# Hybrid DeltaNet, Hyena and mixture-of-experts step: key products of the delta stage kept in two weight buffers and used again by the other direction

## The chip, the cores and the metric

The kernel runs on one core of a Trainium2 chip. The metric is the device time of one execution in microseconds (us), the median of several runs. All arithmetic is 32-bit floating point.

## The reference, cut to what matters

One layer is computed for 512 latent tokens and 128 context tokens. The part that the change touches is the chunked gated delta rule, which runs over the tokens in both directions, for four heads of 128 channels:

```python
decay = jnp.exp(jnp.where(incl, gc[..., :, None] - gc[..., None, :], -jnp.inf))
kb = k * beta[..., None]
lower = jnp.where(strict, jnp.einsum('bhncd,bhnsd->bhncs', kb, k) * decay, 0.0)
rhs = jnp.concatenate([v * beta[..., None], kb * jnp.exp(gc)[..., None]], -1)
sol = lax.linalg.triangular_solve(eye + lower, rhs, left_side=True, lower=True, unit_diagonal=True)
a_intra = jnp.einsum('bhncd,bhnsd->bhncs', q, k) * decay
def step(s, xs):
    v_new = ui - jnp.einsum('bhck,bhkv->bhcv', wi, s)
    o = jnp.einsum(..., qi * jnp.exp(gi), s) + jnp.einsum(..., ai, v_new)
    s = s * jnp.exp(gl) + jnp.einsum(..., ki * jnp.exp(gl - gi), v_new)
...
o_f, s_f = chunk_gated_delta(q, k, v, g[0], beta[0], s0_f)
o_b, s_b = chunk_gated_delta(rev(q), rev(k), rev(v), rev(g[1]), rev(beta[1]), s0_b)
o = o_f + rev(o_b)
```

The products of keys with keys and of keys with queries do not depend on the direction. Decay, beta and the triangular masks do. Around this stand a projection, a Hyena branch with a Fourier transform, gates, an output projection, and 16 experts.

## The kernel before, in words

The five engines each run a list of instructions of their own and meet at semaphores. The order of the program: filter and spectra, projections of the Hyena columns, of q, k and v, then the delta stage (about 320 to 504 us of the span), the projection of z, gates and output projection, router, and the experts.

**The delta stage** takes the 640 tokens as five tiles of 128 and runs in five steps (`p` = 0 to 4). In each step direction 0 and direction 1 (`r`) work on one tile each, with `TILE = ((0,1,2,3,4),(3,2,1,0,4))`: direction 0 takes the latent tiles 0, 1, 2, 3, direction 1 takes 3, 2, 1, 0, and step 4 (`PROMPT`) is the context tile for both. So a tile that one direction had in step 0 comes to the other in step 3, and one of step 1 in step 2. Direction `r` owns the PSUM banks 4r to 4r+3.

**One step**, by engine (lines are those of the code printed below and of the profile):
- VectorE writes `dLnT` = minus beta times key-key products times decay (`minus_L`, L1796), which reads the products from a PSUM bank (`key_bank`). TensorE turns it (L589).
- The triangular system is inverted by doubling, levels 1 to 6. In each of the levels 1 to 5 TensorE makes a product from `dLnT` and `dMh` for both directions (step names `W1`, `W2`, ...), ScalarE copies it out (`dW`, L1315), TensorE makes two products per direction (`MM`, `MU`), and VectorE blends these with masks into `dMh` and `dUh` (`blend`, L1827, four per level).
- Behind level 1 TensorE also makes the query-key products (`query_key`, into bank 3 of the direction), which VectorE multiplies with the decay (`dAT`, L1878, step name `AT`). Behind level 2 VectorE scales the queries (`dQG`, L1881). At level 3 (`KT_LEVEL`) TensorE turns the keys of both directions (L615); ScalarE scales the turned keys twice, by head, into `dKG` and `dKD` (L1333, eight instructions of 128 x 128 per direction, direction 0 behind the copies of level 3, direction 1 behind those of level 4).
- In the steps 0, 1 and 4 the values are turned as well (L610, L1324).
- At the end: level 6, the key-key products for the next step (`next_KK(0)` ahead of the last level's second product, `next_KK(1)` behind it), then on TensorE the products named `WT`, `V` and `OS` for both directions, between them copies of ScalarE (L1337) and VectorE (`dU` L1885 and L1889, `dVN` L1896). The outputs and states of step p are added by VectorE during level 1 of step p+1 (`outputs`, L1810, L1817).
- ScalarE's exponentials of the decays are L1287 and L1307; the decay rows come back from memory by POOL's queue (L1452).

**Weights** go through four ring slots of 2 MB (and three more places). SyncE's queue issues their loads in one fixed order, and waits ahead of each for the last reader of the slot (L439). Around the delta stage the order is: z (slot 3), `mod8` (slot 0), `ga0` (slot 1), and `gb0`, which waits for the projection of z. `mod8` is read by TensorE in the second quarter of the projection of z, `ga0` first by VectorE behind the last outputs of the delta stage (L1910). Before the change, `mod8` is issued at 282.86 us and `ga0` at 327.40 us of the span, so that slots 0 and 1 hold weights during the stage without being read.

Of the kernel before, what the change touches and what calls it, by code (L numbers as in the profile page):

```python
# [29 lines left out]
ALU = mybir.AluOpType  # L30
# [153 lines left out]
def build(nc, T, O):  # L184

    ctx = ExitStack()
    with ctx:
# [241 lines left out]
        def _(sp):  # L429
# [5 lines left out]
            for n, (s, src, before) in enumerate(loads):  # L435
                if before:
                    sp.wait_ge(sem(before[0]), before[1])
                dst = wslot(s, src.shape[1]) if len(src.shape) == 3 else slot(s)[:, 0:src.shape[1]]
                sp.dma_start(dst, src).then_inc(slot_full[s], 16)  # L439
                if n == 0:  # L440
                    sp.dma_start(h[:, 0:ST, :], T["x_sample"].rearrange("(t p) d -> p t d", p=P)).then_inc(sem("x_in"), 16)
                    sp.dma_start(h[:, ST, :], T["x_prompt"]).then_inc(sem("x_in"), 16)
                    sp.dma_start(posc, T["pos_col"]).then_inc(sem("x_in"), 16)
                    sp.dma_start(posr, T["pos_row"]).then_inc(sem("x_in"), 16)
                if n == 5:
                    sp.dma_start(ck[:, CK_FIRST:], T["const_ck"][:, CK_FIRST:]).then_inc(sem("loaded_delta"), 16)
# [71 lines left out]
        def wait_decays(engine, p, r):  # L518
            if p:
                engine.wait_ge(sem(f"decay_in{r}"), 16 * p)  # L520
            else:
                engine.wait_ge(sem(f"dn_R{r}"), 1)

# [34 lines left out]
        def delta_pe(pe, mm):  # L558
# [19 lines left out]
            for p in range(NT):  # L578
# [20 lines left out]
                for lev in range(1, LEVELS - 1):  # L599
                    for r in range(2):  # L600
                        dve(r, f"PM{lev - 1}")
                        in_halves(r, 0, 0, lambda hh, half, o: mm(o, dLnT[r][half, hh, half], dMh[r][half, hh, :])).then_inc(sem(f"dn_pe{r}"), 1)
# [31 lines left out]
                def next_KK(r):  # L634
                    pe.wait_ge(sem(f"dn_kgd{r}"), 8 * p + (4 if prompt else 8))
                    if p + 1 < PROMPT or p + 1 == PROMPT and r == 0:
                        issue_KK(p + 1, r)
# [509 lines left out]
        def _(act):  # L1147
# [141 lines left out]
            for p in range(NT):  # L1289
# [6 lines left out]
                if p == 0:  # L1296

                    act.wait_ge(sem("inv_mm"), 4)
                    for r, name in enumerate(("state_delta_fwd", "state_delta_bwd")):
                        act.dma_start(state[r], T[name].rearrange("h k v -> k h v")).then_inc(sem("state_in"), 16)  # L1300
                    for r in range(2):
                        decays(0, r)
                for r in range(2 if p < PROMPT else 0):
# [7 lines left out]
                for lev in range(1, LEVELS):  # L1311
# [5 lines left out]
                    if lev == 1 and p == 0:  # L1317
                        silu(CONV - 1)
                    for r in range(2):
# [6 lines left out]
                    if lev >= KT_LEVEL and lev < KT_LEVEL + 2:  # L1326
                        r = lev - KT_LEVEL
                        keys = bank[3 if p == PROMPT else 4 * r + 3]
                        pe_(0 if p == PROMPT else r, "KT")
                        for dst, scale in ((dKG, d_negegc), (dKD, d_edk))[p == PROMPT:]:  # L1330
                            for hh in range(HEADS):
                                x = 8 * TILE[r][p] + 4 * r + hh
                                A(dst[r][:, hh, :], keys[:, P * hh:P * hh + P], ACT.Copy, scale=scale[:, x:x + 1]) \  # L1333
                                    .then_inc(sem(f"dn_kgd{r}"), 1)
                for r in range(2 if p < PROMPT else 0):
# [106 lines left out]
        def _(pool):  # L1442
            pool.wait_ge(sem("dec"), DEC_GC)
            pool.dma_start(decay_dram.rearrange("r a c -> a r c"), decay_columns.rearrange("a (r c) -> a r c", r=2)).then_inc(sem("decay_out"), 16)
            pool.wait_ge(sem("decay_out"), 16)
# [60 lines left out]
        def _(dve):  # L1506
# [284 lines left out]
            def minus_L(p, r):  # L1791

                dve.wait_ge(sem(f"dn_D{r}"), p + 1)
                dve.wait_ge(sem("dn_KK0" if p == PROMPT else f"dn_KK{r}"), p + 1)
                for hh in range(HEADS):
                    pre_LT[r].add(V.scalar_tensor_tensor(dLnT[r][:, hh, :], key_bank(p, r)[:, P * hh:P * hh + P],  # L1796
# [54 lines left out]
            for p in range(NT):  # L1851
# [15 lines left out]
                for lev in range(1, LEVELS - 1):  # L1867
# [6 lines left out]
                    for r in range(2):  # L1874
                        t = TILE[r][p]
                        if lev == 1:
                            pe_(0 if p == PROMPT else r, "QK")
                            ds[r].add(V.tensor_tensor(dAT[r], bank4(0 if p == PROMPT else r, 3), dD[r], ALU.mult))  # L1878
# [397 lines left out]
PROMPT = NT - 1  # L2276

# [81 lines left out]
```

## Time and profile before

| | us |
|---|---|
| median of 3 runs | 1404.44 |
| lowest and highest of them | 1402.01, 1405.63 |
| the profiled execution, its own time | 1405.76 |
| its span, first to last instruction | 1403.9 |

The profile is of one execution. PE is TensorE's products and PEld its weight loads, DVE is VectorE, ACT is ScalarE, SP is SyncE, POOL is GpSimd. TensorE was granted 0.981 of its full clock over the span. A row of the timeline gives start and duration in us, engine, line, operation, what was written from what, how many instructions were merged, and in brackets how long the engine stood idle before and who released it. A 32-bit product shows as two instructions on PE, so four products of one head each are x8, and 8 products of 64 x 64 are x16; a turn by TensorE shows as one instruction. A row of busy time by stretch gives from and to, the length, then busy us and instructions of PE, PEld, DVE, ACT and POOL, the clock granted to TensorE as a share of full speed, the busy share of the DMA engines, and GB/s.

### The profile page before, as it was taken

To read this page: it belongs to the slowest core of one execution; us is meant where nothing else is said; L and a number is where in the kernel's file an instruction comes from. 1 tells how busy PE (TensorE), PEld (TensorE's weight loads), DVE (VectorE), ACT (ScalarE), POOL (GpSimd) and SP (SyncE) were. 2 spreads that over 40 slices of the span, in tenths; PEclk is the share of its full clock that TensorE was granted. 3 is DMA by queue.
4 is the path that set the end of the run, shared out by engine and by line. 5 is a ranking of instruction groups with operands and counts; after the bars stand their busy time and mean duration, and the time that the engine had idled before them with its cause. 6 is when DMAs were issued, how large, how long until landed. Compare 5 with 4: busy or idle time off the path is not lost.

```text
span 1403.9 us, 23548 instructions
## 1 busy us (share of the span) xinstructions
PE 1320.4 (94%) x10404; PEld 725.0 (52%) x10404; DVE 586.9 (42%) x1283; ACT 228.5 (16%) x464; POOL 140.6 (10%) x122
## 2 busy tenths in 40 slices
PE   6999999999999899999999968999999999999991
PEld 1455554657888865666754423344444443334430
DVE  6223235636777644534324773242322222222205
ACT  4311122235433321100100030000000000000001
POOL 0000000000000000000000000222222222213122
PEclk9999999999999999999999988999999999999996
DMA  9831214112000004210154189999999999999976
GB/s 385 375 113 36 100 78 154 60 61 93 17 18 18 2 17 192 77 60 0 60 180 165 42 344 341 405 393 399 399 403 392 400 398 401 398 400 400 414 282 159
DMA packets 32960, 302.88 MB, mean 216 GB/s; under 512 B 4401, under 2 KB 7601, under 8 KB 16348
## 3 DMA queue, kind: packets, MB, share of 16 engines
q1 hardware_dynamic: 21308, 272.51, 48.3%
q0 software_dynamic: 8432, 19.45, 5.5%
q10 hardware_dynamic: 3120, 9.44, 1.7%
q8 instruction: 82, 1.34, 0.4%
q14 instruction: 18, 0.15, 0.0%
HBM read 285.08 MB, written 17.87 MB: 216 GB/s over the span
## 4 chain that ended last, share of the span: by engine, by line
PE 58%; DVE 4%; DMA 3%; issue 0%; ACT 0%; SPq 0%; DVEq 0%
PE bank L690 57%; DMA front<-w_e_down_dram 3%; PE bank L1119 1%; DVE stats L2234 0%; DMA y_dram<-front,misc 0%; DMA front<-u_dram,misc 0%; DVE misc L2100 0%; DVE hbuf L2240 0%; DVE misc L2098 0%; DMA hbuf<-y_dram 0%; PE bank L1121 0%; DVE front L2101 0%; DVE front L1612 0%; DVE hbuf L2250 0%; DVE hbuf L2242 0%
## 5 line engine op out<-in xcount | busy, mean ns | idle before, releaser
L690 PE MATMUL bank<-front,ring 128*128 128x128 f32 (+3 forms) x1416 | 403.5, 444 | 3.4 <-ACT misc L1156 1.6
L690 PE MATMUL bank<-ring,front 128*32 128x256 f32 (+3 forms) x2640 | 350.8, 458 | 3.2 <-DVE front L2154 2.3
L690 PEld LDWEIGHTS bank<-front,ring 128*128 128x128 f32 (+1 forms) x1416 | 224.1, 190 | 183.2 <-issue 162.6
L690 PE MATMUL bank<-front 128*32 128x256 f32 (+4 forms) x3080 | 289.3, 359 | 9.4 <-DVE front L1827 4.8
L690 PEld LDWEIGHTS bank<-ring,front 128*32 128x32 f32 (+3 forms) x2640 | 152.2, 126 | 195.5 <-issue 161.6
L690 PEld LDWEIGHTS bank<-front 128*32 128x32 f32 (+3 forms) x3080 | 166.7, 136 | 119.9 <-issue 83.0
L690 PE MATMUL bank<-hbuf,front 128*32 128x256 f32 (+3 forms) x728 | 107.4, 433 | 0.4 <-DVE hbuf L1633 0.4
L1481 POOL DMA_INDIRECT y_dram<-front,misc x64 | 82.8, 1293 | 152.0 <-DVE front L2203 137.4
L2166 DVE STREAM_TRANSPOSE front<-front 32x256 f32<-32x256 f32 x180 | 78.2, 434 | 14.8 <-DMA front<-u_dram,misc 9.6
L690 PEld LDWEIGHTS bank<-hbuf,front 128*32 128x32 f32 (+2 forms) x728 | 55.8, 138 | 48.3 <-issue 32.0
L1633 DVE SCALAR_TENSOR_TENSOR front<-bank,pk,front 128x511 f32<-128x511 f32 x64 | 32.2, 545 | 101.2 <-ACT front L1216 100.6
L1827 DVE COPY_PREDICATED front<-ck,bank 128x256 f32<-128x256 uint32 (+1 forms) x120 | 52.8, 443 | 34.1 <-PE bank L690 26.2
L2197 DVE SCALAR_TENSOR_TENSOR front<-bank,misc 128x512 f32<-128x512 f32 x16 | 12.0, 750 | 103.0 <-PE bank L690 103.0
L2184 DVE TENSOR_TENSOR front<-bank,front 128x512 f32<-128x512 f32 x16 | 11.1, 691 | 105.0 <-issue 85.6
L1907 DVE TENSOR_TENSOR front<-bank,front 128x320 f32<-128x320 f32 x56 | 27.5, 491 | 65.5 <-PE bank L690 65.2
L1405 ACT ACTIVATE front<-bank 128x512 f32<-128x512 f32 x16 | 9.6, 597 | 257.6 <-PE bank L690 257.6
L1455 POOL DMA_DIRECT2D u_dram<-front x5 | 2.7, 536 | 375.1 <-DVE front L2035 375.1
L690 PE MATMUL bank<-front,misc 64*64 64x64 f32 (+1 forms) x912 | 39.0, 232 | 1.0 <-ACT misc L1315 1.0
L1411 ACT ACTIVATE front<-bank 128x256 f32<-128x256 f32 x16 | 6.1, 384 | 205.9 <-PE bank L690 205.9
L2177 DVE COPY front<-bank 128x256 f32<-128x256 f32 x16 | 6.8, 424 | 78.5 <-PE bank L1121 78.5
L1373 ACT ACTIVATE front<-front 128x320 f32<-128x320 f32 x32 | 15.0, 470 | 146.6 <-DVE front L1907 146.6
L1474 POOL DMA_INDIRECT y_dram<-front,misc x16 | 24.9, 1556 | 131.7 <-DVE front L2197 131.7
(311 smaller groups left out, 936.4 us busy)
## 6 DMA issues: line engine op xcount, KB each, us to landing
ring<-w_e_down_dram SPq DMA_DIRECT2D x18, 2048.0 KB, 27.0
ring<-w_e_gate_dram SPq DMA_DIRECT2D x16, 2048.0 KB, 26.8
ring<-w_e_up_dram SPq DMA_DIRECT2D x16, 2048.0 KB, 25.2
front<-w_e_gate_dram SPq DMA_DIRECT2D x12, 2048.0 KB, 27.1
front<-w_e_up_dram SPq DMA_DIRECT2D x12, 2048.0 KB, 26.6
ring<-w_in_dram SPq DMA_DIRECT2D x11, 2048.0 KB, 7.7
front<-w_e_down_dram SPq DMA_DIRECT2D x11, 2048.0 KB, 29.2
ring<-w_mod_dram SPq DMA_DIRECT2D x10, 2048.0 KB, 12.4
```

The source lines that it names most:

```text
L690: return pe.matmul(out, lhsT, rhs, start=(k == 0), stop=(k == n - 1))
L1119: pe.transpose(bank[6][:, P * j:P * j + P], hd[:, P * j:P * j + P], ident)
L1373: A(c[i][j], c[i][j], ACT.Sigmoid).then_inc(sem("zg"), 1)
L1405: A(sil, bank[0][:, :], ACT.Silu).then_inc(sem("sil_s"), 1)
L1474: pool.indirect_dma_start(y_halves, bass.IndirectOffsetOnAxis(ap=add_row[:, 0, e:e + 1], axis=0), ys, None, compute_op=ALU.add).then_inc(s ...
L1481: pool.indirect_dma_start(y_quarters, bass.IndirectOffsetOnAxis(ap=prompt_add[:, q, e:e + 1], axis=0), ysc[lanes, :], None, compute_op=ALU ...
L1633: cs_.add(V.scalar_tensor_tensor(out, bank[b][:, o[0] - shift:o[1] - shift], w[:, tap_:tap_ + 1], out, ALU.mult, ALU.add))
L1827: return V.copy_predicated((dMh, dUh)[which][r][part, :, :], m, data)
L1907: sums.add(V.tensor_tensor(out, a, b, ALU.add))
L2166: V.transpose(dst[32 * q:32 * q + 32, :, :], src[:, :, q, :]).then_inc(sem("x_turned"), 1)
L2184: V.tensor_tensor(hd, bank[1][:, :], sil, ALU.mult).then_inc(sem("hid_s"), 1)
L2197: V.scalar_tensor_tensor(ys, bank[7][:, :], aff[:, 0, e:e + 1], g2s, ALU.mult, ALU.mult).then_inc(sem("ys"), 1)
```

## The change

`SHARED = 2`. In the steps 0 and 1 ScalarE copies the key-key products, the query-key products and the turned keys of each tile (128 x 512 each, one per kind, tile and direction: 12 copies) into slot 0 (`KK`, `KT`) and slot 1 (`QK`) of the ring. In the steps 2 and 3 TensorE makes none of these three: VectorE and ScalarE read the copies that the other direction left. VectorE reads the copies in the steps 0 and 1 too. The loads of `mod8` and `ga0`, which would write slots 0 and 1, wait until the copies have been read in step 3. One semaphore of POOL's queue is shared with another (`decay_out` becomes part of `decay_in0`).

```diff
@@ SyncE, loads
+                if chunks[n][0] == "mod8":
+                    for r in range(2):
+                        sp.wait_ge(sem(f"dn_LT{r}"), 4 * PROMPT)
+                        sp.wait_ge(sem(f"dn_kgd{r}"), 8 * PROMPT)
+                if chunks[n][0] == "ga0":
+                    for r in range(2):
+                        sp.wait_ge(sem(f"dn_dve{r}"), DVE_N * (PROMPT - 1) + DVE["AT"])
...
+        def again(p):
+            return SHARED <= p < PROMPT
+        def kept(kind, t):
+            a = 4 * P * t + (SLOT // 2 if kind == "KT" else 0)
+            return slot(1 if kind == "QK" else 0)[:, a:a + HEADS * P]
+        def wait_kept(engine, p, r, kind):
+            engine.wait_ge(sem("kept"), kept_value(PROMPT - 1 - p, kind, 1 - r) if again(p) else kept_value(p, kind, r))
@@ TensorE
-                        in_halves(r, 0, 0, lambda hh, half, o: mm(o, dLnT[r][half, hh, half], dMh[r][half, hh, :])).then_inc(sem(f"dn_pe{r}"), 1)
+                        in_halves(r, 0, 0, lambda hh, half, o: mm(o, dLnT[r][half, hh, half], dMh[r][half, hh, :])) \
+                            .then_inc(sem(f"dn_pe{r}"), 2 if again(p) and lev in (1, KT_LEVEL) else 1)
+                        if again(p):
+                            continue
...
-                    if p + 1 < PROMPT or p + 1 == PROMPT and r == 0:
+                    if p + 1 < SHARED:
+                        pe.wait_ge(sem("kept"), kept_value(p, "KT", r))
+                    if p + 1 < SHARED or p + 1 == PROMPT and r == 0:
                         issue_KK(p + 1, r)
@@ ScalarE
+                def keep(kind, p, r, src):
+                    A(kept(kind, TILE[r][p]), src, ACT.Copy).then_inc(sem("kept"), 1)
+                def keep_keys(p):
+                    for r in range(2):
+                        act.wait_ge(sem(f"dn_KK{r}"), p + 1)
+                        keep("KK", p, r, key_bank(p, r)[:, :])
+                if p == 0:
+                    keep_keys(0)
...
+                    if lev == 1 and p < SHARED:
+                        for r in (0, 1) if p else (1, 0):
+                            pe_(r, "QK")
+                            keep("QK", p, r, bank[4 * r + 3][:, :])
...
-                        keys = bank[3 if p == PROMPT else 4 * r + 3]
-                        pe_(0 if p == PROMPT else r, "KT")
+                        keys = kept("KT", TILE[r][p]) if again(p) else bank[3 if p == PROMPT else 4 * r + 3]
+                        if again(p):
+                            wait_kept(act, p, r, "KT")
+                        else:
+                            pe_(0 if p == PROMPT else r, "KT")
+                        if p < SHARED:
+                            keep("KT", p, r, keys[:, :])
...
+                if p + 1 < SHARED:
+                    keep_keys(p + 1)
@@ VectorE
-                dve.wait_ge(sem("dn_KK0" if p == PROMPT else f"dn_KK{r}"), p + 1)
+                if p < PROMPT:
+                    wait_kept(dve, p, r, "KK")
+                else:
+                    dve.wait_ge(sem("dn_KK0"), SHARED + 1)
+                keys = kept("KK", TILE[r][p]) if p < PROMPT else key_bank(p, r)
...
-                            pe_(0 if p == PROMPT else r, "QK")
-                            ds[r].add(V.tensor_tensor(dAT[r], bank4(0 if p == PROMPT else r, 3), dD[r], ALU.mult))
+                            if p < PROMPT:
+                                wait_kept(dve, p, r, "QK")
+                                products = kept("QK", t).rearrange("p (h c) -> p h c", h=HEADS)
+                            else:
+                                pe_(0, "QK")
+                                products = bank4(0, 3)
+                            ds[r].add(V.tensor_tensor(dAT[r], products, dD[r], ALU.mult))
```

## Rows read from the trace of the kernel before

**Rows 1.** The page's chain that ended last: shares of the span by engine.
```profile
PE 58%; DVE 4%; DMA 3%; issue 0%; ACT 0%; SPq 0%; DVEq 0%
```

**Rows 2.** Busy time by stretch: delta step 2, and the experts.
```profile
400.00:436.00 36.00, 34.26 (x658) 32.12 (x657) 27.24 (x75) 12.21 (x34) 1.07 (x2) 1.00 0.06 17
...
851.00:1364.00 513.00, 509.31 (x4610) 212.43 (x4612) 146.26 (x318) 26.54 (x49) 117.25 (x89) 0.99 1.00 395
```

**Rows 3.** Timeline of step 2: blends of levels 2, 3 and 4, and between.
```profile
413.87 1.84 DVE L1827 COPY_PREDICATED front<-ck,bank 128x256 f32<-128x256 uint32 x4
...
415.61 1.28 DVE L1881 TENSOR_TENSOR front<-hbuf,front 128x512 f32<-128x512 f32 x2
415.62 0.42 PEld L615 LDWEIGHTS bank<-ck,front 128*128 128x128 f32 x4
...
418.13 1.84 DVE L1827 COPY_PREDICATED front<-ck,bank 128x256 f32<-128x256 uint32 x4 [1.24 <-PE bank L690]
...
421.16 1.84 DVE L1827 COPY_PREDICATED front<-ck,bank 128x256 f32<-128x256 uint32 x4 [1.19 <-PE bank L690]
```

**Rows 4.** Timeline: the ends of step 2 and of step 3.
```profile
427.43 0.68 PE L690 MATMUL bank<-front,misc 64*64 64x64 f32 x16
...
428.05 11.94 PE L690 MATMUL bank<-front 128*128 128x128 f32 x104
...
434.66 1.13 DVE L1896 TENSOR_SCALAR front<-bank,dec 128x128 f32<-128x128 f32 x4 [0.66 <-PE bank L690]
...
463.34 0.68 PE L690 MATMUL bank<-front,misc 64*64 64x64 f32 x16
...
470.29 1.13 DVE L1896 TENSOR_SCALAR front<-bank,dec 128x128 f32<-128x128 f32 x4 [0.66 <-PE bank L690]
```

**Rows 5.** Timeline, TensorE's weight loads in level 1 of step 2.
```profile
407.35 0.54 PEld L690 LDWEIGHTS bank<-front 64*64 64x64 f32 x16 [0.31 <-DVE front L1827]
...
409.23 0.54 PEld L690 LDWEIGHTS bank<-misc,front 64*64 64x64 f32 x16 [0.29 <-DVE front L1817]
```

**Rows 6.** Timeline of ScalarE in steps 0 and 1, with its idle time.
```profile
327.40 0.69 ACT L1215 ACTIVATE hbuf<-bank,pk 128x512 f32<-128x512 f32 x1 [5.43 <-PE bank L690]
...
355.98 0.60 ACT L1337 ACTIVATE front<-bank 128x512 f32<-128x512 f32 x1 [2.96 <-PE bank L690]
...
374.58 0.38 ACT L1315 ACTIVATE misc<-bank 128x256 f32<-128x256 f32 x1 [4.24 <-PE bank L690]
...
383.83 0.85 ACT L1315 ACTIVATE misc<-bank 128x256 f32<-128x256 f32 x2 [0.62 <-PE bank L690]
384.58 2.16 ACT L1333 ACTIVATE front<-bank,dec 128x128 f32<-128x128 f32 x8
386.87 0.85 ACT L1315 ACTIVATE misc<-bank 128x256 f32<-128x256 f32 x2
```

**Rows 7.** Groups of ScalarE instructions by form: busy us, mean ns of one.
```profile
L1307 ACT ACTIVATE front<-misc 128x512 f32<-128x512 f32 x6 | 3.8, 630 | 18.8 <-PE bank L690 18.8
...
L1307 ACT ACTIVATE front<-bank 128x512 f32<-128x512 f32 x2 | 1.1, 583 | 0.0
```

**Rows 8.** A stretch of the router (columns as Rows 2); sixteen like products in two places.
```profile
840.00:843.00 3.00, 0.85 (x4) 0.26 (x2) 2.82 (x16) 0.00 (x0) 0.00 (x0) 0.50 1.02 418
...
851.14 5.42 PE L690 MATMUL bank<-ring,front 128*64 128x512 f32 x16 [2.34 <-DVE front L2154]
...
1207.28 3.60 PE L690 MATMUL bank<-hbuf,front 128*64 128x512 f32 x16
```

**Rows 9.** Step 3's last scaled keys; first read of `ga0`; load landings (median us).
```profile
456.66 2.16 ACT L1333 ACTIVATE front<-bank,dec 128x128 f32<-128x128 f32 x8
...
508.85 0.69 DVE L1910 TENSOR_TENSOR front<-ring 128x512 f32<-128x512 f32 x1
...
ring<-w_in_dram SPq DMA_DIRECT2D x11, 2048.0 KB, 7.7
...
front<-w_mod_dram SPq DMA_DIRECT2D x2, 2048.0 KB, 29.3
```

More of the change, by code:

```diff
@@ L519, in wait_decays, with kept_value @@
             if p:
-                engine.wait_ge(sem(f"decay_in{r}"), 16 * p)
+                engine.wait_ge(sem(f"decay_in{r}"), 16 * (p + 1 - r))
             else:
                 engine.wait_ge(sem(f"dn_R{r}"), 1)
+        def again(p):
[3 more added lines that the diff above has]
+            return slot(1 if kind == "QK" else 0)[:, a:a + HEADS * P]
+        def kept_value(p, kind, r):
+            if kind == "KK":
+                return 6 * p + 1 + r
+            return 6 * p + (3 + (r if p else 1 - r) if kind == "QK" else (5, 6)[r])
+        def wait_kept(engine, p, r, kind):
+            engine.wait_ge(sem("kept"), kept_value(PROMPT - 1 - p, kind, 1 - r) if again(p) else kept_value(p, kind, r))
         def key_bank(p, r):
@@ L1443, in _ @@
             pool.wait_ge(sem("dec"), DEC_GC)
-            pool.dma_start(decay_dram.rearrange("r a c -> a r c"), decay_columns.rearrange("a (r c) -> a r c", r=2)).then_inc(sem("decay_out"), 16)
-            pool.wait_ge(sem("decay_out"), 16)
+            pool.dma_start(decay_dram.rearrange("r a c -> a r c"), decay_columns.rearrange("a (r c) -> a r c", r=2)).then_inc(sem("decay_in0"), 16)
+            pool.wait_ge(sem("decay_in0"), 16)
             for p in range(1, NT):
@@ L1793, in minus_L @@
                 dve.wait_ge(sem(f"dn_D{r}"), p + 1)
-                dve.wait_ge(sem("dn_KK0" if p == PROMPT else f"dn_KK{r}"), p + 1)
+                if p < PROMPT:
[3 more added lines that the diff above has]
+                keys = kept("KK", TILE[r][p]) if p < PROMPT else key_bank(p, r)
                 for hh in range(HEADS):
-                    pre_LT[r].add(V.scalar_tensor_tensor(dLnT[r][:, hh, :], key_bank(p, r)[:, P * hh:P * hh + P],
+                    pre_LT[r].add(V.scalar_tensor_tensor(dLnT[r][:, hh, :], keys[:, P * hh:P * hh + P],
                                                          d_negbeta[:, x(p, r, hh):x(p, r, hh) + 1], dD[r][:, hh, :], ALU.mult, ALU.mult))
@@ L2276 @@
 PROMPT = NT - 1
+SHARED = 2
 def without(table, *dropped):
```

## The prediction

> **What bounds the kernel now.** I read the chain of work that ended last first: 58% of the span is TensorE, DMA 3%, VectorE 4% [rows 1]. But this share is an average. By stretches, the experts (513 us) keep TensorE busy 509 us and the DMA engines wholly [rows 2]; they start from work behind the delta stage and their loads are issued when TensorE frees a slot, so a delta stage that is shorter by x starts all of this x earlier. What counts is the stage itself. There TensorE is busy 34.26 of the 36 us of step 2 [rows 2], which looks like its bound, yet the timeline shows that it is often only the last of three engines in a ring: product, copy by ScalarE, product, blend by VectorE, product. Without other work one turn takes 3.03 us, as from the blend of level 3 to that of level 4, 1.84 us of it the blends [rows 3]. A product that TensorE makes inside a turn costs time only where the next blend waits for it.
>
> **The change, part by part.**
>
> *Turned keys, steps 2 and 3 (a gain).* From the blends of level 2 to those of level 3 the turn takes 418.13 - 413.87 = 4.26 us, not 3.03, and VectorE's idle time before it, 1.24 us, is ended by TensorE; between stands L615 for each direction, ahead of the level's products [rows 3]. Without it the turn falls to 3.03. It can't fall lower: VectorE scales queries from 415.61 for 1.28 us, that is until 416.89, and 413.87 + 3.03 = 416.90 [rows 3]. Gain 4.26 - 3.03 = 1.23 us per step, step 3 like step 2: **-2.46**. Bounds: 0.6 per step if one of the two turns were hidden, 1.24 (all idle time).
>
> *Query-key products, steps 2 and 3 (nothing).* TensorE waits around them anyway: the level's product of direction 1 starts at 407.35 when a blend of VectorE ends, and the next one at 409.23 when VectorE's state update does [rows 5]. Their cover is VectorE's outputs of the step before; if that went, each would cost eight instructions.
>
> *Key-key products for steps 2 and 3 (a small gain).* Those of direction 0 lie ahead of a product that waits for ScalarE's last copy, so they cost nothing. Those of direction 1 head the 104 instructions that TensorE runs back to back, 11.94 us or 0.115 each, so eight are 0.92 [rows 4]. But the next product needs VectorE's copy of the inverse, so not all of it is won. Step 3's end has no such products for direction 1: from the last level's second product to VectorE's scaling for direction 1 it takes 470.29 - 463.34 = 6.95 us, step 2's takes 434.66 - 427.43 = 7.23 [rows 4]. Gain 0.28, at the ends of the steps 1 and 2: **-0.56**. Bounds 0 and 2 x 0.92.
>
> *Twelve copies by ScalarE, steps 0 and 1 (added).* The nearest row, a 128 x 512 instruction out of a bank, takes 583 ns [rows 7], and an instruction starts about 0.10 before the one ahead ends (383.83 + 0.85 = 384.68 against 384.58 [rows 6]), so it holds the engine 0.48 us. Eight copies are covered: the first key-key pair by 5.43 us in which ScalarE then waits for the projection, the second by 2.96 us idle ahead of the `WT` copy, the query-key pairs by idle time like the 4.24 us ahead of level 2 [rows 6]. Without that cover: 8 x 0.58 = 4.7 us. The copies of turned keys stand ahead of the eight scalings. At level 3 ScalarE has 0.62 us idle behind these [rows 6], which covers 0.48. At level 4 it has not: the eight end at 384.58 + 2.16 = 386.74, the next could start 0.10 earlier, level 5's copy starts at 386.87 [rows 6], slack 0.23. So 0.48 - 0.23 = 0.25 late, and level 5's products with VectorE behind them; two steps: **+0.50**. Bounds 0 and 4 x 0.58 = 2.3.
>
> *Scalings out of a weight buffer, steps 2 and 3 (changed source).* No row has a scaled 128 x 128 out of SBUF. The same exponential takes 630 ns out of SBUF and 583 out of PSUM [rows 7]: 0.047 more. If that holds per instruction, eight need 0.38 more, of which 0.23 is slack, so levels 4 and 5 are each 0.15 late, four times: **+0.59**. Bounds 0 and 4 x 0.38 = 1.5. I take the like-for-like row though its size is four times this one's. The Trainium skill (VectorE: DVE Perf Modes, section The TRN2 errata) speaks against the change here: reads from SBUF pay a fixed extra cost per instruction whatever the size, 52 cycles of 1.2 GHz for ScalarE against PSUM. By an estimate from that page it is 0.043 each and the sum about 0.1 us lower; the row agrees, at 0.047, for its size.
>
> *VectorE reading copies in place of banks (nothing).* The scaling of queries reads SBUF and takes 1.28 us for two [rows 3]; I cost the product with the decay the same out of either. Its waits for the copies fall under the cover above.
>
> *Two loads moved behind the scalings of step 3 (nothing).* SyncE's queue now waits there; queued behind `mod8` are `ga0` and then `gb0`, which waits for the projection of z in any case. The last scaling ends at 456.66 + 2.16 = 458.82; `ga0` is first read at 508.85 [rows 9], 50 us later. POOL's decay rows go through another queue and the DMA engines are 6% busy [rows 2]; a load like these lands in 7.7 us [rows 9]. POOL's shared semaphore orders as before.
>
> **Sum:** -2.46 - 0.56 + 0.50 + 0.59 = **-1.93 us**. Against the profiled execution's own 1405.76 that gives 1403.8; it lies 1.3 above the median 1404.44, within the spread of the runs, so the forecast for the median is 1404.44 - 1.93 = **1402.5**. All good bounds together: -2.48 - 1.84 = -4.3 (1400.1). All bad, with the covered copies still covered: -1.2 + 2.3 + 1.5 = +2.6 (1407.0).
>
> **Rivals.**
> 1. *TensorE is the bound of steps 2 and 3 after all*, as 34.26 busy of 36 us suggests [rows 2]. Then each removed group counts whole: per step, 2 x 0.92 key-key, 2 x 0.92 query-key and 1.2 of turns make 4.9, twice 9.8; with the added 1.09 the time is 1404.4 - 8.7 = 1395.7. Against it: the rows in which TensorE waits for VectorE [rows 5]. 6%.
> 2. *The clock falls at the start of steps 2 and 3* (slower than before). Without query-key products TensorE has only one 0.68 us group [rows 4] in the 1.88 us between two VectorE waits [rows 5]. In the router, where it was busy 0.85 of 3 us, 0.50 of the clock was granted (1.2 GHz), and sixteen products that take 3.60 elsewhere then took 5.42 [rows 8]: 1.82 us per fall. Two falls: 1402.5 + 3.6 = 1406.1; it decides as soon as both steps lose over 1 us each. Against it: step 2 held 1.00 throughout [rows 2]. The Trainium skill (TensorE: Matmul & The Clock Gate, Part 1) has the slow clock as the default that activity releases. 7%.
> 3. *The loads come late* (slower by more). If both took as long as the slowest like load, 29.3 us [rows 9], one behind the other, `ga0` would land at 458.8 + 58.6 = 517.4, 8.6 after its need: 1402.5 + 8.6 = 1411.1. It decides from 25 us per load. Against it: quiet DMA engines [rows 2]. 3%.
> 4. *The gain is given back behind the stage*, by another phase of the expert loads against TensorE, both nearly full [rows 2]: 1404.4. Against it: both start from the same products. 8%.
>
> **How the numbers follow.** A measurement of this kernel can tell about 0.3% (4.2 us) from no change. The forecast has 76%. The median's own noise, 1 to 2 us of the 3.6 us spread of the runs, and the bounds put a tenth of that under 1400.2. So faster: 6% + 7% = 13%. Slower (over 1408.7): rival 3 and 1% of accidents, 4%. The same: 83%. The range reaches from 1399.6, the good bounds with half a us of noise, to 1405.8, which takes in rival 4 and nearly half of rival 2; left out are rivals 1 and 3, the rest of 2 and some noise, under 20%.
>
> **What would show it.** Right: in steps 2 and 3 the blends of level 3 start about 3.0 us behind those of level 2, and no L615 row is there; in steps 0 and 1 the blends of level 5 come some 0.25 later than 3.03; the scalings of eight take about 2.5 us in steps 2 and 3; `WT` starts 0.3 earlier; the delta stage is about 2 us shorter, the experts as long as before. Wrong: level 1 of steps 2 and 3 becomes shorter (rival 1), a granted clock under 1.00 between 400 and 460 us (rival 2), VectorE idle at `ga0`'s first read until a DMA ends (rival 3), or a shorter stage with an unchanged end (rival 4).

## The result, and the profile after

| | before | after |
|---|---|---|
| median | 1404.44 (1402.01 to 1408.01, 17 runs) | 1406.29 (1405.05 to 1410.84, 17 runs) |
| the profiled execution, its own time | 1405.76 | 1407.47 |
| its span | 1403.9 | 1405.4 |

Times in us. The ratio is 1.002, with a 95% interval of 1.0013 to 1.0027: slower by 1.8 to 3.8 us, where 1.9 us less were forecast. In a second set of runs it was 1.0016 (1.0006 to 1.0026). The median is 0.5 above the forecast range. By the prediction's own line of 4.2 us this still counts as "the same", which it gave 83%, but that line was drawn too wide: the interval is only 1 us to either side.

Busy time by stretch, answering [rows 2] (columns as there): levels 1 and 2 of steps 2 and 3, within the first of these 410 to 414 us, and the experts.

```profile
406.00:412.00 6.00, 2.97 (x58) 2.45 (x57) 5.46 (x14) 1.13 (x3) 0.54 (x1) 0.82 0.29 75
412.00:418.00 6.00, 6.00 (x137) 5.98 (x135) 4.37 (x11) 0.77 (x2) 0.00 (x0) 0.61 0.01 3
...
410.00:414.00 4.00, 3.04 (x55) 3.02 (x56) 3.40 (x12) 0.20 (x1) 0.00 (x0) 0.50 0.01 2
...
442.00:448.00 6.00, 3.08 (x66) 2.57 (x66) 5.45 (x14) 1.17 (x3) 0.54 (x1) 0.95 0.24 74
448.00:454.00 6.00, 5.80 (x152) 5.47 (x151) 4.88 (x13) 0.77 (x2) 0.00 (x0) 0.77 0.02 4
...
851.00:1364.00 513.00, 506.59 (x4604) 211.36 (x4606) 147.19 (x323) 26.57 (x49) 117.57 (x89) 0.99 1.00 395
```

Step 2 held a clock of 1.00 [rows 2]. Now TensorE is busy only 2.97 of the 6 us in which the clock falls. From 410 to 414 us it is granted 0.50, the lower of its two levels (1.2 GHz), and from 412 to 418 it is busy all the time at 0.61, because the same products take longer. In the experts the clock and the DMA rate are as they were. The chain that ended last, answering [rows 1], is still TensorE's:

```profile
PE 55%; DMA 6%; DVE 4%; issue 0%; ACT 0%; SPq 0%; DVEq 0%
```

TensorE's weight loads in level 1 of step 2, answering [rows 5], and one of level 3:

```profile
407.20 0.54 PEld L717 LDWEIGHTS bank<-front 64*64 64x64 f32 x16 [0.87 <-DVE front L1880]
409.09 0.54 PEld L717 LDWEIGHTS bank<-front 64*64 64x64 f32 x16 [1.34 <-DVE front L1880]
410.96 0.93 PEld L717 LDWEIGHTS bank<-misc,front 64*64 64x64 f32 x16 [1.33 <-DVE front L1870]
...
419.40 0.54 PEld L717 LDWEIGHTS bank<-misc,front 64*64 64x64 f32 x16 [0.16 <-ACT misc L1353]
```

The waits for VectorE are still there, at the same spacing (407.35 and 409.23 [rows 5] became 409.09 and 410.96), but each is now 1.3 us in which no weights are loaded (1.2 us without a product), and from 410.96 sixteen loads take 0.93, not 0.54. VectorE in step 2, answering [rows 3]; first the blends of level 1 in the kernel before, then levels 1 to 5 in the changed kernel:

```profile
410.90 1.78 DVE L1827 COPY_PREDICATED front<-ck,bank 128x256 f32<-128x256 uint32 x4
```

```profile
412.64 0.79 DVE L1880 COPY_PREDICATED front<-ck,bank 128x256 f32<-128x256 uint32 x2
413.94 0.44 DVE L1880 COPY_PREDICATED front<-ck,bank 128x256 f32<-128x256 uint32 x1 [0.51 <-PE bank L717]
414.79 0.44 DVE L1880 COPY_PREDICATED front<-ck,bank 128x256 f32<-128x256 uint32 x1 [0.41 <-PE bank L717]
...
417.10 1.85 DVE L1880 COPY_PREDICATED front<-ck,bank 128x256 f32<-128x256 uint32 x4 [0.69 <-PE bank L717]
418.85 1.28 DVE L1939 TENSOR_TENSOR front<-hbuf,front 128x512 f32<-128x512 f32 x2
420.14 1.85 DVE L1880 COPY_PREDICATED front<-ck,bank 128x256 f32<-128x256 uint32 x4
423.20 1.85 DVE L1880 COPY_PREDICATED front<-ck,bank 128x256 f32<-128x256 uint32 x4 [1.22 <-PE bank L717]
426.23 1.84 DVE L1880 COPY_PREDICATED front<-ck,bank 128x256 f32<-128x256 uint32 x4 [1.18 <-PE bank L717]
```

From level 2 to level 3 it takes 420.14 - 417.10 = 3.04, as forecast (4.26 before). But the four blends of level 1 are torn apart by waits for TensorE, and level 1 to level 2 takes 417.10 - 412.64 = 4.46 where before had 413.87 - 410.90 = 2.97: **1.49 given back, in a turn in which nothing but the query-key products (and where VectorE reads them) was edited**. Step 3 gives back 0.92 (3.89). The end of step 2, answering [rows 4]:

```profile
429.47 0.68 PE L717 MATMUL bank<-front,misc 64*64 64x64 f32 x16 [1.04 <-ACT misc L1353]
...
434.63 1.13 DVE L1954 TENSOR_SCALAR front<-bank,dec 128x128 f32<-128x128 f32 x4 [1.37 <-PE bank L717]
436.41 1.13 DVE L1954 TENSOR_SCALAR front<-bank,dec 128x128 f32<-128x128 f32 x4 [0.66 <-PE bank L717]
```

436.41 - 429.47 = 6.94 (7.23 before). ScalarE, answering [rows 6, 7]: first the timeline of steps 0 and 2, then the groups by form.

```profile
329.03 0.69 ACT L1242 ACTIVATE hbuf<-bank,pk 128x512 f32<-128x512 f32 x1 [4.46 <-PE bank L717]
...
347.47 0.85 ACT L1353 ACTIVATE misc<-bank 128x256 f32<-128x256 f32 x2
348.22 0.59 ACT L1332 ACTIVATE ring<-bank 128x512 f32<-128x512 f32 x1
348.70 2.18 ACT L1380 ACTIVATE front<-bank,dec 128x128 f32<-128x128 f32 x8
350.70 0.73 ACT L1353 ACTIVATE misc<-bank 128x256 f32<-128x256 f32 x2
...
422.75 2.43 ACT L1380 ACTIVATE front<-ring,dec 128x128 f32<-128x128 f32 x8
425.08 0.83 ACT L1353 ACTIVATE misc<-bank 128x256 f32<-128x256 f32 x2
```

```profile
L1380 ACT ACTIVATE front<-bank,dec 128x128 f32<-128x128 f32 x40 | 11.0, 396 | 0.0
L1380 ACT ACTIVATE front<-ring,dec 128x128 f32<-128x128 f32 x32 | 9.7, 390 | 0.0
L1332 ACT ACTIVATE ring<-bank 128x512 f32<-128x512 f32 x12 | 7.0, 592 | 1.7 <-PE bank L717 1.7
```

The copies cost 592 ns each. The one at 348.22 makes level 5's copies late; the ones under idle time are hidden (4.46 us are still idle ahead of 329.03). Eight scalings from the buffer take 2.43, from a bank 2.18. The means of one by form (390 and 396) seem to say the opposite, but neighbours overlap (eight of 390 ns would be 3.12 us, not 2.43); busy time per instruction, 9.7 / 32 = 0.303 and 11.0 / 40 = 0.275, agrees with the timeline.

The loads answer [rows 9]: VectorE's first read of `ga0` starts as soon as the instruction ahead of it is done, without a wait for a DMA.

```profile
510.32 0.69 DVE L1968 TENSOR_TENSOR front<-ring 128x512 f32<-128x512 f32 x1
```

### The profile page after: what moved, and what is told of

Read it like the earlier page. It is cut to its first block, busy times and chain, and to the rows that moved or that the text cites. A ratio compares the mean times of both kernels' runs of the same rounds, so it can differ in the third digit from the quotient of the medians.

```text
span 1405.4 us, 23407 instructions
## 1 busy us (share of the span) xinstructions
PE 1315.0 (94%) x10324; PEld 719.1 (51%) x10324; DVE 587.5 (42%) x1283; ACT 235.2 (17%) x476; POOL 140.7 (10%) x122
## 3 DMA queue, kind: packets, MB, share of 16 engines
q8 instruction: 81, 1.33, 0.4%
## 4 chain that ended last, share of the span: by engine, by line
PE 55%; DMA 6%; DVE 4%; issue 0%; ACT 0%; SPq 0%; DVEq 0%
PE bank L717 54%; DMA front<-w_e_down_dram 3%; DMA front<-w_e_up_dram 3%; PE bank L1146 1%; DVE stats L2292 0%; DMA y_dram<-front,misc 0%; DMA hbuf<-y_dram 0%; DMA front<-u_dram,misc 0%; DVE misc L2158 0%; DVE hbuf L2298 0%; DVE misc L2156 0%; DVE front L2159 0%; PE bank L1148 0%; DVE front L1661 0%; DVE hbuf L2308 0%
## 5 line engine op out<-in xcount | busy, mean ns | idle before, releaser
L717 PE MATMUL bank<-front 128*32 128x256 f32 (+4 forms) x3048 | 284.2, 359 | 12.3 <-DVE front L1880 7.2
L717 PEld LDWEIGHTS bank<-front 128*32 128x32 f32 (+3 forms) x3048 | 163.2, 136 | 121.3 <-issue 82.4
L717 PE MATMUL bank<-hbuf,front 128*32 128x256 f32 (+3 forms) x696 | 102.8, 439 | 0.4 <-DVE hbuf L1682 0.4
L1530 POOL DMA_INDIRECT y_dram<-front,misc x64 | 82.8, 1294 | 151.3 <-DVE front L2261 136.7
L717 PEld LDWEIGHTS bank<-hbuf,front 128*32 128x32 f32 (+2 forms) x696 | 51.9, 136 | 48.0 <-issue 32.1
L717 PE MATMUL bank<-misc,front 64*64 64x64 f32 x800 | 34.4, 228 | 4.1 <-DVE front L1870 3.1
```

Of the source, the lines that this page charges most:

```text
L717: return pe.matmul(out, lhsT, rhs, start=(k == 0), stop=(k == n - 1))
L1530: pool.indirect_dma_start(y_quarters, bass.IndirectOffsetOnAxis(ap=prompt_add[:, q, e:e + 1], axis=0), ysc[lanes, :], None, compute_op=ALU ...
```

## The experiments

To set the runs beside each other I measure the same things in each trace. A **head** is the time from the blends of level 1 to those of level 2 (steps 2 and 3), a **tail** from the blends of level 5 to those of level 1 in the next step (steps 1 and 2), the **end** from step 4's last blends to the first 128 x 512 product behind it, and the **stage** from step 0's level-1 blends to that product. A **fall** is the excess of one of these five places over its value at a clock of 1.00 (heads 2.97; tail 1 22.87, 22.74 with the turned keys shared, 22.45 with key-key products shared as well; tail 2 22.62, or 22.33 without its key-key products; end 10.51). Inside the stage the clock is under 1.00 in the places with a fall and nowhere else. The ends of the two `_fill` kernels are longer by 0.24 and 0.07 at a clock of 1.00; matmuls were added there. Each ratio below is against executions of before that were run in the same set (medians 1404.17 to 1405.59).

| kernel, one profiled execution each | head 2 | head 3 | tail 1 | tail 2 | end | stage | less falls |
|---|---|---|---|---|---|---|---|
| before | 2.97 | 2.97 | 22.87 | 22.62 | 10.51 | 169.79 | 169.79 |
| r_before | 2.96 | 2.96 | 22.88 | 22.62 | 10.51 | 169.78 | 169.78 |
| after | 4.46 | 3.89 | 22.45 | 22.33 | 10.51 | 169.63 | 167.22 |
| r_after | 3.45 | 4.42 | 22.45 | 22.32 | 11.42 | 170.04 | 167.20 |
| r_after2 | 3.55 | 4.47 | 24.01 | 22.32 | 11.44 | 171.79 | 167.22 |
| r_after3 | 4.49 | 3.90 | 22.45 | 22.33 | 10.51 | 169.66 | 167.21 |
| r_after4 | 3.59 | 4.50 | 24.01 | 22.31 | 11.47 | 171.87 | 167.20 |
| e_qk_back | 2.97 | 2.96 | 24.01 | 22.33 | 10.51 | 168.85 | 167.29 |
| e_qk_one | 2.97 | 4.28 | 22.45 | 22.33 | 11.47 | 169.49 | 167.22 |
| e_qk_drop | 3.48 | 4.00 | 22.85 | 22.60 | 11.55 | 172.30 | 169.72 |
| e_loads_late | 2.97 | 2.96 | 22.86 | 22.61 | 10.51 | 169.75 | 169.75 |
| e_kt_only | 2.96 | 2.97 | 22.74 | 22.61 | 11.54 | 168.78 | 167.75 |
| e_kt_late | 2.96 | 2.97 | 22.74 | 22.62 | 11.55 | 168.28 | 167.24 |
| e_keys | 2.96 | 2.96 | 22.44 | 23.91 | 10.51 | 168.25 | 166.67 |
| e_kt_fill | 2.97 | 2.96 | 22.75 | 22.62 | 10.75 | 167.52 | 167.52 |
| e_keys_fill | 2.97 | 2.96 | 22.46 | 22.34 | 10.58 | 166.78 | 166.78 |

### r_after: the changed kernel again

> The changed kernel once more, for further samples. Theory A (the clock): in the profile of after, TensorE's granted clock fell in level 1 of the steps 2 and 3, and the levels 1 and 2 took 1.50 and 0.92 us longer; if that is the cause, every execution shows it, with times 1.5 to 3 us above before, and a mean clock below that of before. Theory B (the start): the profile of after was 1.62 us later already at the key products of step 0, in products of the first 35 us that ran slower; if that is all, a further sample has it or not by chance and its median equals before's within 1 us. Theory C (the loads): the two late loads cost something behind the stage; then the stretch from the last scaling of step 4 to the end is longer than before's 904 us by over 1 us.

1406.49 against 1404.35 (35 runs of before): ratio 1.0016 (1.0006 to 1.0026). The heads fall again, with other sizes, and the end of step 4 falls too. So the loss is real, and its size differs between executions. The median is 2.1 above before's, so theory B, which allows 1 us, is not enough.

### e_qk_back: query-key products back, without a reader

```diff
                         if again(p):
+                            if lev == 1:
+                                heads(r, 3, lambda hh, o: mm(o, tile(p, r, kT, hh), tile(p, r, qT, hh)))
                             continue
```

> The changed kernel in which TensorE makes the query-key products of the steps 2 and 3 again, at their old place, without a reader (the kept ones are used). Theory A: TensorE is then as busy at the start of these steps as before, the clock stays at 1.00, the level 2 blends follow those of level 1 by 3.0 us as before, and the kernel is about 2.4 us faster than the changed one and about 2 us faster than before. Theory B or C: no change against the changed kernel beyond 0.5 us, since this work is hidden behind VectorE.

1402.47, ratio 0.9984 (0.9976 to 0.9993): 16 products whose result nobody reads make the kernel about 4 us faster than the changed one, where theory A expected 2.4 and the others no change. TensorE's timeline in level 1 of step 2, and two stretches:

```profile
407.18 0.68 PE L719 MATMUL bank<-front 64*64 64x64 f32 x16 [0.64 <-DVE front L1882]
407.79 1.16 PE L719 MATMUL bank<-hbuf,front 128*128 128x128 f32 x8
409.07 0.68 PE L719 MATMUL bank<-front 64*64 64x64 f32 x16
409.68 1.16 PE L719 MATMUL bank<-hbuf,front 128*128 128x128 f32 x8
410.95 0.68 PE L719 MATMUL bank<-misc,front 64*64 64x64 f32 x16
```

```profile
390.00:400.00 10.00, 8.27 (x79) 8.09 (x80) 5.65 (x19) 2.98 (x6) 0.00 (x0) 0.83 0.01 2
...
406.00:412.00 6.00, 5.13 (x85) 4.34 (x83) 5.48 (x14) 1.11 (x3) 0.54 (x1) 1.00 0.29 79
```

The products start where they did without these (407.18, 409.07, 410.95 against 407.20, 409.09, 410.96 in after), so as time on the path they are free, just as forecast. They fill the two waits of 1.2 us, and the clock stays at 1.00 there. This execution fell elsewhere, in tail 1 (0.83), where the key-key products are gone. Of the 4.0 us, the two heads account for 2.2, their mean loss in the five profiles of the changed kernel; where the other 1.8 were won is not shown.

### e_qk_drop: before, with these products alone left out

```diff
-                        if lev == 1 and p and not (prompt and r):
+                        if lev == 1 and p in (1, 4) and not (prompt and r):
```

The query-key products of steps 2 and 3 are left out, so their share of the outputs is missing. The product ahead of them adds two to its semaphore in their place.

> The kernel before with nothing changed but that the query-key products of the steps 2 and 3 are left out (the product with the decay then reads what lies in the bank, so this part of the output is left out). Theory A: the clock falls in the steps 2 and 3 and the kernel is 2 to 3 us slower than before, though it does less. Theory B or C: within 0.5 us of before.

1407.34, ratio 1.0019 (1.0008 to 1.0030). No copies, no buffers, no moved loads, less work, and slower. Its level 1 of step 2:

```profile
406.52 0.68 PE L691 MATMUL bank<-front 64*64 64x64 f32 x16 [1.21 <-DVE front L1828]
408.40 1.12 PE L691 MATMUL bank<-misc,front 64*64 64x64 f32 x16 [1.20 <-DVE front L1818]
409.30 1.06 PE L691 MATMUL bank<-front,misc 64*64 64x64 f32 x16
```

Products of 0.68 take 1.12 behind the two empty waits; the stretch 406 to 412 was granted 0.72. The stage is 2.51 longer, in the heads (0.51, 1.03) and at the end (1.04).

These are single profiles, but the clock that was granted over the whole span is on record for every execution. It is 0.974 to 0.979 in the twelve of `r_after` and 0.976 to 0.980 in the twelve of `e_qk_drop`, against 0.979 to 0.984 in the 35 of before beside them; with the products put back (`e_qk_back`) it is 0.980 to 0.984 again.

### e_loads_late: before, with the two loads delayed alone

The waits ahead of `mod8` and `ga0` as in the change, nothing else.

> The kernel before with nothing changed but that the loads of mod8 and ga0 wait for the same events of step 3 as in the changed kernel. Theory C: 1 us or more slower than before, lost behind the stage. Theories A and B: within 0.5 us of before, mod8 and ga0 land about 475 us, 30 us ahead of their readers.

1405.36, ratio 1.0004 (0.9994 to 1.0014), the stage as before. The interval alone would still allow a loss of up to 2 us; but in the profile nothing waits for the loads, and behind the stage this execution takes 898.1 us, before's two 899.4 and 897.8. So no cost of the loads is seen.

### e_kt_only and e_kt_late: the turned keys alone

`e_kt_only` shares only the turned keys, and the load of `ga0` is not moved. `e_kt_late` also moves direction 1's copy:

```diff
-                        if p < SHARED:
+                        if p < SHARED and r == 0:
                             keep("KT", p, r, keys[:, :])
...
+                    if lev == KT_LEVEL + 2 and p < SHARED:
+                        keep("KT", p, 1, bank[7][:, :])
```

> The kernel before with the sharing of the turned keys alone: key-key and query-key products are made as before, the four copies of the turned keys stand where the changed kernel has them. Theory A (the clock fell because the query-key products left the first level of steps 2 and 3; the removal of the turned keys two levels later costs no clock): granted clock 1.00 in the stretches from 400 to 470 us; from the blends of level 2 to those of level 3 3.03 us in steps 2 and 3 where before takes 4.26 (-1.23 each, -2.46), and +0.27 at level 5 of steps 0 and 1 (+0.53), so -1.9 against before, about 1402.5 us. Rival theory D (any matmul group taken out of steps 2 and 3 lowers the clock): a clock below 1.00 behind level 2 and the gain of 2.46 given back in part or wholly, 1404 us or above.

> As e_kt_only, but the copy of direction 1's turned keys stands behind the PSUM copies of level 5 and of level 6 on ScalarE's queue begin after it, so that it no longer delays level 5 of steps 0 and 1. If the +0.27 per step of the changed kernel is that copy in ScalarE's queue ahead of the scalings and of level 5's copies: the step from the blends of level 4 to those of level 5 is back at 3.03 us in steps 0 and 1 and the time is -2.4 against before, about 1402.0 us. If it is another thing (the wait of TensorE for the copies, or direction 0's copy): as e_kt_only, 1402.5 us.

1402.82, ratio 0.9987 (0.9978 to 0.9997), and 1402.91, ratio 0.9990 (0.9980 to 0.9999). Heads and tails hold 1.00, and level 2 to 3 takes 3.03 in both: taking these matmuls out costs no clock, theory D falls for them. Level 4 to 5 of steps 0 and 1 takes 3.29 in the first and 3.03 in the second, so the 0.27 was ScalarE's queue. The medians don't show that half microsecond, and both fell by 1.0 at the end of step 4 in the profiled execution.

### e_keys: all but the query-key products

Turned keys and key-key products shared, query-key products made as before, direction 1's copy late, the load of `ga0` not moved.

> Turned keys and key-key products shared, query-key products made by TensorE and read from their bank as before, no copies of query-key products, no later load of ga0, direction 1's copy of the turned keys late. Theory A: clock 1.00 from 400 to 470 us; -2.46 for the turned keys, -0.56 for the key-key products at the tails of steps 1 and 2 (0.28 each), 0 to +0.1 for the scalings from SBUF, so about -2.9 against before, 1401.5 us: the changed kernel with the part that cost the clock left out. Rival theory D: the clock falls at the start of steps 2 and 3 here too, since the key-key products are gone just ahead of it, and the time is 1403 us or above.

1402.29, ratio 0.9992 (0.9983 to 1.0001), which does not tell it from before. Both theories hold in part. The heads stay at 2.96 with the key-key products gone just ahead of them, as A says and D does not, and less its fall the stage is 3.1 shorter than before. But the 2.9 us that A expected of the time did not come, and tail 2, which lost its own key-key products, fell, which is nearer to D:

```profile
422.00:426.00 4.00, 2.23 (x52) 1.91 (x49) 2.85 (x10) 0.76 (x2) 0.00 (x0) 1.00 0.00 0
426.00:430.00 4.00, 4.00 (x24) 4.00 (x23) 2.12 (x8) 1.96 (x4) 0.00 (x0) 0.57 0.02 4
```

It took 1.58 of that back, more than both tails together had won.

### e_qk_one: half of the filling

The changed kernel with `if lev == 1 and r == 0:` in the edit of `e_qk_back`.

> The changed kernel with direction 0's query-key products alone (half of them) made at their old place in steps 2 and 3, without a reader. Theory A says only that the clock in level 1 of steps 2 and 3 stands between that of the changed kernel (0.5 to 0.8 in the stretches 406 to 412 and 442 to 454 us) and 1.00, and the time between 1402.5 and 1406.5 us; if these four matmuls are enough, the clock is 1.00 and the time 1402.5 us, if they add nothing, it is 1406.5 us. A theory by which the loss is a longer wait in the first level and not the clock (the reads from the weight buffers, ScalarE's queue) expects 1406.5 us with both spacings of the changed kernel.

1402.88, ratio 0.9991 (0.9981 to 1.0000). In this execution step 2 kept its clock and step 3 did not. TensorE's timeline in level 1 of step 3:

```profile
443.80 0.68 PE L719 MATMUL bank<-front 64*64 64x64 f32 x16
445.55 0.68 PE L719 MATMUL bank<-misc,front 64*64 64x64 f32 x16 [1.07 <-DVE front L1872]
...
447.36 0.91 PE L719 MATMUL bank<-misc,front 64*64 64x64 f32 x16 [0.66 <-DVE front L1872]
```

With the first wait filled the product at 445.55 still takes 0.68; the one at 447.36 takes 0.91, and 448 to 454 was granted 0.74. A longer wait as such, without the clock, would have left both spacings of the changed kernel; that theory falls. The median is as low as with all the products, although this execution, at 1406.51 one of the two slowest of its twelve, lost 2.3 us to falls; how often half the filling is enough is not shown.

### r_before, and e_kt_fill: the end of step 4

```diff
                 next_KK(0)
+                if prompt:
+                    for hh in range(HEADS):
+                        mm(bank[7][:, P * hh:P * hh + P], kT[:, hh, 0:P], kT[:, hh, 0:P])
...
                 if prompt:
+                    for hh in range(3):
+                        mm(bank[7][:, P * hh:P * hh + P], kT[:, hh, 0:P], kT[:, hh, 0:P])
                     for r in range(2):
                         dve(r, "U")
```

> The kernel before once more, for a second look at its clock in the stage. Theory A (the clock falls where TensorE was given less to do, in a different one of the thin places in each execution): 1.00 from 330 to 510 us but for at most one place, and from the level-1 blends of step 0 to the first matmul behind step 4 169.8 us plus about 1 to 1.5 us for each fall. If the fall at the end of step 4 that several of the kernels show (10.51 us from the last blends to the first matmul behind the stage become 11.4 to 11.6) has nothing to do with the edits, it may stand here too.

> As e_kt_late, with seven matmuls of 128x128 without a reader for TensorE at the end of step 4: four in the 1.04 us that it waits for ScalarE's copies of level 6, three in the 0.56 us that it waits for VectorE behind that. Theory A: the clock is 1.00 from 490 to 510 us (e_kt_late: 0.93 and 0.90), from the last blends to the first matmul behind the stage 10.5 us, not 11.55, plus at most 0.2 for matmuls that are in the way; time 1401.5 to 1402.2 us where e_kt_late has 1402.9. If the fall there depends on something else, 11.4 us or more and no gain on e_kt_late, or 0.3 us lost by the seven matmuls.

Before's second execution has no fall (stage 169.78). `e_kt_fill` came to 1401.56, ratio 0.9978 (0.9968 to 0.9989), the fastest here. TensorE at the end of step 4, first in `e_kt_late`, then in `e_kt_fill`:

```profile
496.34 0.68 PE L709 MATMUL bank<-front,misc 64*64 64x64 f32 x16 [1.04 <-ACT misc L1338]
497.59 7.22 PE L709 MATMUL bank<-front 128*128 128x128 f32 x48 [0.56 <-DVE front L1921]
504.65 1.68 PE L709 MATMUL bank<-front,ring 128*128 128x512 f32 x5
```

```profile
493.55 0.68 PE L714 MATMUL bank<-front,misc 64*64 64x64 f32 x16
494.16 2.72 PE L714 MATMUL bank<-front 128*128 128x128 f32 x22
497.21 3.84 PE L714 MATMUL bank<-front 128*128 128x128 f32 x32 [0.33 <-DVE front L1933]
500.88 5.35 PE L714 MATMUL bank<-front,ring 128*128 128x512 f32 x18
```

The waits of 1.04 and 0.56 are gone from the rows (one of 0.33 is left, as before has it), the clock is 1.00, the end takes 10.75 instead of 11.55: the seven products cost 0.24 of the 1.04 that they save. Since the end does not fall in every execution (table), one profile does not prove that they held the clock; the ratios lean that way, 0.9978 against 0.9990 in `e_kt_late`, with intervals that overlap.

### r_after2, r_after3, r_after4, and e_keys_fill: where the rest of the loss is

`e_keys_fill` is `e_keys` with four such products in ScalarE's wait of steps 1 and 2 (where direction 0's key-key products were) and the seven of `e_kt_fill`.

> The changed kernel, a third profiled execution. The stage (from step 0's level-1 blends to the first matmul behind step 4) without any fall of the clock is worked out at 167.2 us from the two profiles there are (169.63 less 1.49 and 0.92; 170.04 less 0.48, 1.45 and 0.91), 2.6 less than before, while the medians say 2.2 more than before. If theory A holds for all of it, most executions lose more than the two profiled ones: three to five falls in the five thin places (tails of steps 1 and 2, heads of steps 2 and 3, end of step 4), 4 to 6 us, and a stage of 171 to 173 us. If this execution too has a stage of 169.6 to 170.1 us, the rest of the loss, about 2 us, lies outside the stage.

> The changed kernel, a fourth profiled execution: as the third. Theory A: falls in other places or of another size than in the third, the stage 167.2 us plus their sum.

> The changed kernel, a fifth profiled execution: as the third. Theory A: falls in other places or of another size than in the third and fourth, the stage 167.2 us plus their sum.

> As e_keys, with matmuls without a reader in the waits where its clock or that of its relatives fell: four of 128x128 while TensorE waits for ScalarE's copies of level 6 in steps 1 and 2 (the place where direction 0's key-key products were), and the seven of e_kt_fill at the end of step 4. Theory A: no fall from 330 to 510 us; stage 169.8 - 2.46 (turned keys) - 0.6 (direction 1's key-key products gone from the tails of steps 1 and 2) + 0.06 (scalings) + 0.24 (the seven matmuls, as in e_kt_fill) = 167.0 us, the time 0.3 to 0.6 us below e_kt_fill: about 1401.2 us. If the key-key products of direction 0 are what stood in the way, the gain of 0.6 is gone and it is like e_kt_fill.

The three give 1407.63, 1408.10 and 1408.95. The third profiled execution by stretch, at tail 1, head 3 and the end:

```profile
390.00:400.00 10.00, 9.27 (x78) 9.19 (x79) 5.49 (x19) 2.23 (x4) 0.00 (x0) 0.83 0.01 2
...
442.00:448.00 6.00, 4.41 (x84) 4.25 (x86) 5.04 (x14) 0.38 (x1) 0.00 (x0) 0.59 0.12 33
...
490.00:500.00 10.00, 8.21 (x200) 7.75 (x195) 5.44 (x14) 2.65 (x9) 0.00 (x0) 0.89 0.01 2
```

Less its falls, the stage of all five executions of the changed kernel is 167.20 to 167.22: everything in it that varies is the clock. The falls add up to 2.41, 2.84, 4.57, 2.45 and 4.67, 3.39 in the mean; two of the three new ones are as large as theory A expected, the third is not. `e_keys_fill` has no fall in its profile and a stage of 166.78, shortest of all. Its time, 1402.32, is 1.1 above what was expected; the ratio, 0.9983 (0.9975 to 0.9992), does not tell it from `e_kt_fill`.

**What stays open.** In the mean of the profiles the stage of the changed kernel is 0.8 longer than before (3.39 - 2.57), the whole execution 1.9 (1407.67 against 1405.75), the medians 1.9 and 2.1. About 1 us thus lies outside the stage. It leans to the experts, where rival 4 put it: from their first product to the end of the span the five take 552.5 to 554.4 us, 553.2 in the mean, before's two 552.8 and 551.0, and the nine other kernels 550.6 to 553.3, 551.6 in the mean. But the ranges overlap, and `e_qk_back`, which keeps the copies and the moved loads, takes 551.2; five profiles can't tell that rest from chance.

## Why the prediction was wrong, point by point

**The step that failed: "Query-key products, steps 2 and 3 (nothing)".** The term asked only whether TensorE's time there was on the path, named VectorE's outputs as the cover, and was right in that: with and without the products the next ones start within 0.02 us of each other (`e_qk_back` against after). What it left out, and the prediction carried only as a rival of 7%, is that this hidden work was all that TensorE did in two waits of 1.2 us, and that the granted clock hung on it. Not 0 but 2.20 us were lost in the two heads, in the mean of the five profiles. Removing the products alone costs 2.7 us (`e_qk_drop`, 0.0019 of 1404.35), putting them back alone takes the time from 1406.5 to 1402.5 (`e_qk_back`).

**Rival 2, at 7%, is what happened** in its mechanism and its place, and its sign of being wrong, a clock under 1.00 between 400 and 460 us, appeared. Its counter-argument, that step 2 held 1.00 throughout, was a row of the kernel in which the products still stood, and so said nothing on a kernel without them. That its price, two times 1.82, is near the measured mean of all falls (3.39), and its 1406.1 near the measured 1406.29, is luck: the heads fell by 0.48 to 1.53, in no profile both by over 1 us as it had asked, and the rest came from the tail of step 1, which had lost its key-key products, and from the end of step 4. The Trainium skill (TensorE: Matmul & The Clock Gate, Part 1, A second HAM failure mode) tells of a kernel in which short idle times between groups of matmuls make the clock go back and forth between its two levels. The trace agrees: idle times of no more than 1.34 us ahead of the groups, and sixteen weight loads at 0.54, then 0.93 and then 0.54 us again. The prediction cited the same Part 1 only for the default level.

The other terms, from the stages less their falls (169.79 to 167.22, -2.57 where the sum was -1.93):
- *Turned keys, -1.23 each:* -1.22 and -1.23. Right.
- *Key-key products, -0.28 per tail:* -0.29 twice (tail 1 22.74 to 22.45, tail 2 22.62 to 22.33; end of step 2 6.94 against 7.23). Right as time, but in tail 1 a fall of 1.56 came with it in three of the eight executions in which nothing stood in their place, and in tail 2 one of 1.58 in one of the eight.
- *Turned keys' copies, +0.25 each:* +0.27 and +0.26, and shown by moving the copy. Right, cover and slack included.
- *Scalings out of the buffer, +0.15 four times:* +0.03 per step (levels 3 to 4 take 3.06, not 3.03), 0.06 and not 0.59. Mis-sized: eight take 0.25 more (2.43 against 2.18), not 0.38, so the slack of 0.23 covers nearly all of it. The row of the exponentials [rows 7] was not like this one: 0.03 per instruction, not 0.047.
- *Tail 1, nothing:* 0.13 shorter with the turned keys shared alone (22.74). Not forecast. It stands at the second products of level 6, which take 0.82 us in step 1 of before and 0.68 in `e_kt_late`; why is open.
- *Loads, VectorE's sources, the eight covered copies (nothing):* right.

Rival 1 falls: the removed key-key products are 2 x 0.92 per step on TensorE and won 0.29. Rival 3 falls: VectorE does not wait at `ga0`'s first read. Rival 4 does not explain the loss in the stage, where the gain went back in the turn just ahead of the one that was shortened; for the 1 us behind it, it is not excluded. The range failed at its upper end because it took in less than half of rival 2, whose own time, 1406.1, lay above it.

## What to carry to other kernels

Work that is hidden behind a wait may still hold the clock: before taking matmuls out, look at what TensorE has left between the waits on both sides, and price a fall of the clock there (here 0.5 to 1.6 us each) against the gain. If a thin place appears, a few matmuls without a reader inside the wait can give the clock back at almost no time (less its falls, the stage of `e_qk_back` is 0.07 longer than the changed kernel's); here sixteen of them turned a loss of 0.2% into a gain of 0.2%. Split the length of a stage into its fixed part and its falls, over several profiled executions, before reading a difference of 1 us as the effect of an edit.

## What the runs showed of the hardware

- The clock fell although TensorE ran a group of products every 1.9 us, with waits of 0.87, 1.34 and 1.33 us ahead of their weight loads (after, 407 to 411). Eight products of 128 x 128 per step, put back there, kept it at 1.00 in both steps (`e_qk_back`).
- Sixteen instructions of 64 x 64 take 0.68 us at a granted clock of 1.00 and 1.12 us at 0.50 (`e_qk_back` at 410.95; `e_qk_drop` at 408.40).
- The falls of the changed kernel come in patterns. Where step 0's level-1 blends start at 336.4 us (after, r_after3) it loses 1.5 and 0.9 in the two heads and nothing else; where they start at 333.1 to 334.0 (r_after, r_after2, r_after4) about 0.5 and 1.5 in the heads, 0.9 at the end, and in two of three 1.56 in tail 1. What of that start sets the pattern is not settled.
- The end of step 4, which the change does not touch, fell in seven of the fourteen executions without added matmuls there, in none of before's two. Whether before falls there in other executions stays open.
